# Final scaling and residual add of a gated hybrid decoder layer: prompt output turned on TensorE, one VectorE operation per block

## The edit

The prompt's gated output is turned from features on partitions to tokens on partitions: TensorE transposes it in eight blocks of 128 tokens by 512 features, four 128 x 128 transposes each, into PSUM banks. The input of the prompt and its output have tokens on partitions too (`x_tok`, `y_tok`), so a token's reciprocal is one scalar per partition. VectorE does one operation per block, (block times scalar) plus input, in place in the input buffer. The sums of squares of the prompt are formed with the squares as the stationary operand, two columns of output; the eight sample tokens keep the old layout, in ten columns altogether, and are scaled and added by two small operations. GpSimd has no part in it any more. The input is fetched by two transfers, the prompt's and the samples'.

```diff
-Y_DVE, Y_POOL = ((0, 2), (2, 5), (5, 8), (8, 10), (10, 11)), ((11, 14), (14, 16))
+
+Y_BLOCKS = ((0, 0), (0, 1), (0, 2), (1, 0), (1, 1), (1, 2), (0, 3), (1, 3))
...
-        x_late = raw[:, :, :].rearrange("p s n -> p (s n)")[:, 0:KT * NT].rearrange("p (k t) -> p k t", k=KT)
+        x_late = raw[:, 0:2, :]
+        xs_late = raw[:, 2, 0:KT * TS].rearrange("p (k t) -> p k t", k=KT)
+        Y_BANK = [TR, TV, SC, O1, ST, P[0], P[1], TR]
...
             sp.wait_ge(lo_ready, 136)
-            sp.dma_start(x_late, xT).then_inc(x_again, 16)
-            for q in range(len(Y_DVE)):
-                if q in (2, 4):
-                    sp.wait_ge(y_ready_p, q // 2)
-                    k0, k1 = Y_POOL[q // 2 - 1]
-                    sp.dma_start(yT[:, k0:k1, :], ya_out[:, k0:k1, :]).then_inc(y_out, 16)
-                sp.wait_ge(y_ready, q + 1)
-                k0, k1 = Y_DVE[q]
-                sp.dma_start(yT[:, k0:k1, :], ya_out[:, k0:k1, :]).then_inc(y_out, 16)
-            sp.wait_ge(y_out, 16 * (len(Y_DVE) + len(Y_POOL)))
+            sp.dma_start(x_late, x_tok).then_inc(x_again, 16)
+            sp.dma_start(xs_late, xT[:, :, TP:NT]).then_inc(x_again, 16)
+            for i, (c, q) in enumerate(Y_BLOCKS):
+                sp.wait_ge(y_ready, i + 1)
+                sp.dma_start(y_tok[:, c, 512 * q:512 * q + 512], x_late[:, c, 512 * q:512 * q + 512]).then_inc(y_out, 16)
+                if i == 2:
+                    sp.wait_ge(ys_ready, 1)
+                    sp.dma_start(y_smp, xs_late).then_inc(y_out, 16)
+            sp.wait_ge(y_out, 16 * (len(Y_BLOCKS) + 1))
...
+            def sum_squares(squares, first):
+
+
+                for c in range(2):
+                    pe.matmul(O0[:, c:c + 1], squares[:, 128 * c:128 * c + 128], ones[:, 0:1], start=(first and c == 0),
+                              stop=not first, skip_group_check=True)
+                return pe.matmul(O0[:, 2:2 + TS], ones[:, :], squares[:, TP:NT], start=False, stop=not first,
+                                 skip_group_check=True)
+
+            def turn(i):
+
+                c, q = Y_BLOCKS[i]
+                for t in range(4):
+                    n = 4 * q + t
+                    mm = pe.transpose(Y_BANK[i][:, 128 * t:128 * t + 128], ya_out[:, n, 128 * c:128 * c + 128], ident[:, :])
+                mm.then_inc(turned, 1)
+
             pe.wait_ge(out_acc, KT - 1)
-            pe.matmul(O0[:, 0:NT], ones[:, :], sig_b[:, :], start=True, stop=False)
+            sum_squares(sig_b, True)
+            pe.wait_ge(gate_ready, 8)
+            pe.wait_ge(out_gated, 2 * KT - 2)
+            turn(0)
             pe.wait_ge(last_sq, 1)
-            pe.matmul(O0[:, 0:NT], ones[:, :], m_f[:, :], start=False, stop=True).then_inc(out_ms, 1)
+            sum_squares(m_f, False).then_inc(out_ms, 1)
+            for i in range(1, 5):
+                turn(i)
+            pe.wait_ge(taken, 129 + KT - 2)
+            turn(5)
+            pe.wait_ge(out_gated, 2 * KT)
+            pe.wait_ge(taken, 129 + KT - 1)
+            turn(6)
+            pe.wait_ge(y_ready, 1)
+            turn(7)
...
-            act.activation(sig_a[:, :], O0[:, 0:NT], ACT.Sqrt, bias=eps_t[:, :], scale=1.0 / D_MODEL).then_inc(out_std, 1)
+            act.activation(std_t[:, :], O0[:, 0:2 + TS], ACT.Sqrt, bias=eps_t[:, :], scale=1.0 / D_MODEL).then_inc(out_std, 1)
...
-            pool.wait_ge(out_rstd, 1)
-            pool.wait_ge(out_gated, 2 * KT)
-            pool.wait_ge(x_again, 16)
-            for q, (k0, k1) in enumerate(Y_POOL):
-                y = ya_out[:, k0:k1, :]
-                pool.tensor_tensor(y, y, yb_out[:, :].unsqueeze(1).to_broadcast([128, k1 - k0, NT]), ALU.mult).then_inc(y_scaled_p, 1)
-                pool.wait_ge(y_scaled_p, q + 1)
-                pool.tensor_tensor(y, y, x_late[:, k0:k1, :], ALU.add).then_inc(y_ready_p, 1)
...
-            dve.reciprocal(yb_out[:, :], sig_a[:, :]).then_inc(out_rstd, 1)
+            dve.reciprocal(rstd_t[:, :], std_t[:, :]).then_inc(out_rstd, 1)
             dve.wait_ge(out_rstd, 1)
             dve.wait_ge(out_gated, 2 * KT)
-            dve.wait_ge(x_again, 16)
-
-            for q, (k0, k1) in enumerate(Y_DVE):
-                y = ya_out[:, k0:k1, :]
-                dve.tensor_tensor(y, y, yb_out[:, :].unsqueeze(1).to_broadcast([128, k1 - k0, NT]), ALU.mult).then_inc(y_scaled, 1)
-                dve.wait_ge(y_scaled, q + 1)
-                dve.tensor_tensor(y, y, x_late[:, k0:k1, :], ALU.add).then_inc(y_ready, 1)
+            dve.wait_ge(x_again, 32)
+
+            def finish(i):
+                c, q = Y_BLOCKS[i]
+                dve.wait_ge(turned, i + 1)
+                y = x_late[:, c, 512 * q:512 * q + 512]
+                dve.scalar_tensor_tensor(out=y, in0=Y_BANK[i][:, :], scalar=rstd_t[:, c:c + 1], in1=y,
+                                         op0=ALU.mult, op1=ALU.add).then_inc(y_ready, 1)
...
+            for i in range(2):
+                finish(i)
+            ys = ya_out[:, :, TP:NT]
+            dve.tensor_tensor(ys, ys, rstd_t[:, 2:2 + TS].unsqueeze(1).to_broadcast([128, KT, TS]), ALU.mult).then_inc(y_scaled, 1)
+            finish(2)
+            dve.wait_ge(y_scaled, 1)
+            dve.tensor_tensor(xs_late, ys, xs_late, ALU.add).then_inc(ys_ready, 1)
+            for i in range(3, 8):
+                finish(i)
...
+        "x_tok": A(x_prompt)[0].reshape(2, 128, D_MODEL).transpose(1, 0, 2),
...
-    outputs = {"yT": (128, KT, NT), "npool_p": (128, 8, POOL_BUF), "npool_s": (4, 128, 2, TS, POOL_BUF),
+    outputs = {"y_tok": (128, 2, D_MODEL), "y_smp": (128, KT, TS), "npool_p": (128, 8, POOL_BUF), "npool_s": (4, 128, 2, TS, POOL_BUF),
```

More of the change, by code:

```diff
@@ L66, in outs, with build @@
     return i + 1 if i < 64 else (64 + 2 * (i - 63) if i < 72 else i + 9)
-def build(nc, stream, ada0, ada1, xT, cT, vec, headc, trig, ident_in, sel_in, cnt_in, poolw, spool,
-          sret, yT, npool_p, npool_s, nret_p, nret_s, v_dram):
+def build(nc, stream, ada0, ada1, xT, x_tok, cT, vec, headc, trig, ident_in, sel_in, cnt_in, poolw, spool,
+          sret, y_tok, y_smp, npool_p, npool_s, nret_p, nret_s, v_dram):
     f32, f32r = mybir.dt.float32, mybir.dt.float32r
@@ L160, in build @@
         m_f = sb("m_f", [128, NT], f32, late)
+        std_t = sb("std_t", [128, 2 + TS], f32, late)
+        rstd_t = sb("rstd_t", [128, 2 + TS], f32, late)
         late.close()
@@ L211, in build @@
             sem("out_sq"), sem("out_acc"), sem("out_gated"), sem("last_sq"), sem("out_ms"), sem("out_std"), sem("out_rstd"))
-        x_again, y_scaled, y_ready, y_out = sem("x_again"), sem("y_scaled"), sem("y_ready"), sem("y_out")
-        y_scaled_p, y_ready_p = sem("y_scaled_p"), sem("y_ready_p")
+        x_again, turned, y_scaled, y_ready, y_out = sem("x_again"), sem("turned"), sem("y_scaled"), sem("y_ready"), sem("y_out")
+        ys_ready = sem("ys_ready")
         EARLY_HI = [w_hi[:, 0, :], w_hi[:, 1, :], w_hi[:, 2, :], unit3_hi[:, :], unit4[:, 0, :]]
@@ L1351 @@
     r = run_bass_kernel_spmd(nc, [arrays], core_ids=[0]).results[0]
-    y = r["yT"].transpose(2, 1, 0).reshape(NT, D_MODEL)
-    return (y[:TP].reshape(1, TP, D_MODEL), y[TP:].reshape(TS, 1, D_MODEL),
+    return (r["y_tok"].transpose(1, 0, 2).reshape(1, TP, D_MODEL),
+            r["y_smp"].transpose(2, 1, 0).reshape(TS, 1, D_MODEL),
             r["npool_p"].transpose(2, 1, 0).reshape(1, 1, POOL_BUF, D_POOL),
```

## The computation

```python
m   = g_a * ya + g_b * yb                 # merged branches, (T, 2048)
o   = m @ w_out                           # (T, 2048)
o   = o * rsqrt(mean(o * o, -1) + 1e-6) * g_post
y   = x + gate * o                        # x is the layer's input
```

## Baseline

| what | value |
|---|---|
| time, median of 3 runs | 981.5 us (979.96 to 982.07) |
| span of the profiled execution | 980.5 us |
| TensorE (PE) busy | 927.9 us, 95% |
| VectorE (DVE) busy | 527.5 us, 54% |
| ScalarE (ACT) busy | 420.0 us, 43% |
| GpSimd (POOL) busy | 63.2 us, 6% |
| chain that ended last, by engine | PE 85%, DVE 6%, DMA 6%, ACT 1% |

### Its profile

The page is one execution under the profiler, slowest core; times in us unless marked ns, Lnnn a source line. Parts: engine busy times, 40 slices in busy tenths (PEclk is TensorE's granted clock), DMA queues, the critical chain, the costliest instruction groups (busy, mean ns, idle before and its releaser), DMA issues.

```text
span 980.5 us, 19166 instructions
## 1 busy us (share of the span) xinstructions
PE 927.9 (95%) x7814; PEld 876.2 (89%) x7814; DVE 527.5 (54%) x689; ACT 420.0 (43%) x527; POOL 63.2 (6%) x42
## 2 busy tenths in 40 slices
PE   3778999999999999999999999999999999999992
PEld 1345999999999999999999999999999999999992
DVE  5422476666766667667545434444444444546556
ACT  3211565464654656545334443333333333343320
POOL 0000001101011010112220000000000000000003
PEclk9677999999999999999999999999999999999996
DMA  9999668576485765865555566565566566444434
GB/s 374 406 365 422 269 243 298 184 284 237 176 295 183 298 224 178 302 234 193 193 193 179 197 234 257 202 228 223 217 230 229 204 228 253 171 172 172 173 99 163
DMA packets 38502, 229.95 MB, mean 235 GB/s; under 512 B 6720, under 2 KB 10176, under 8 KB 11584
## 3 DMA queue, kind: packets, MB, share of 16 engines
q1 hardware_dynamic: 38464, 229.39, 62.7%
HBM read 217.16 MB, written 12.22 MB: 234 GB/s over the span
## 4 chain that ended last, share of the span: by engine, by line
PE 85%; DVE 6%; DMA 6%; ACT 1%; issue 1%; SPq 0%; DVEq 0%; ACTq 0%
PE bank L379 26%; PE bank L380 25%; PE bank L381 25%; DMA ada_ring<-ada 5%; PE bank L362 3%; DVE s_t L1032 2%; DVE w_lo L938 2%; PE bank L568 1%; PE bank L505 1%; PE bank L371 1%; DMA sel<-sel_in 1%; DVE ya_out L1262 1%; PE bank L530 1%; DVE ya_out L1260 1%; PE bank L506 0%
## 5 line engine op out<-in xcount | busy, mean ns | idle before, releaser
L379 PE MATMUL bank<-h_hi,w_hi 128*128 128x264 f32 x1504 | 434.9, 289 | 2.7 <-DVE w_lo L938 2.4
L380 PE MATMUL bank<-h_lo,w_hi 128*128 128x264 f32 x1504 | 427.7, 284 | 0.0
L381 PE MATMUL bank<-h_hi,w_lo 128*128 128x264 f32 x1488 | 422.8, 284 | 0.0
L938 DVE TENSOR_TENSOR w_lo<-raw,w_hi 128x2048 fp32r<-128x2048 f32 x133 | 304.3, 2289 | 181.4 <-PE bank L381 179.4
L379 PEld LDWEIGHTS bank<-h_hi,w_hi 128*128 128x128 f32 x1504 | 284.6, 189 | 11.0 <-DVE w_lo L938 5.8
L380 PEld LDWEIGHTS bank<-h_lo,w_hi 128*128 128x128 f32 x1504 | 284.8, 189 | 0.3
L381 PEld LDWEIGHTS bank<-h_hi,w_lo 128*128 128x128 f32 x1488 | 280.3, 188 | 0.0
L634 ACT ACTIVATE w_hi<-raw 128x2048 fp32r<-128x2048 f32 x134 | 256.1, 1912 | 16.9 <-PE bank L381 15.0
L362 PE MATMUL bank<-ada_ring,cpad 128*32 128x256 f32 x512 | 44.4, 488 | 31.3 <-DMA ada_ring<-ada 31.3
L379 PE MATMUL bank<-yb_hi,w_hi 128*128 128x264 f32 x256 | 73.5, 287 | 0.0
L379 PE MATMUL bank<-m_hi,w_hi 128*128 128x264 f32 x256 | 72.8, 284 | 0.0
(11 more groups left out here) (175 smaller groups left out, 909.2 us busy)
## 6 DMA issues: line engine op xcount, KB each, us to landing
raw<-stream SPq DMA_DIRECT2D x136, 1024.0 KB, 4.9
ada_ring<-ada SPq DMA_DIRECT2D x32, 1024.0 KB, 10.0
gate_ring<-ada SPq DMA_DIRECT2D x16, 1024.0 KB, 7.9
s_t<-sret SPq DMA_DIRECT2D x8, 1024.0 KB, 4.9
v_all<-v_dram SPq DMA_DIRECT2D x8, 1024.0 KB, 6.8
nret_s<-s_t SPq DMA_DIRECT2D x8, 1024.0 KB, 8.2
x_t<-xT SPq DMA_DIRECT2D x1, 2112.0 KB, 7.8
raw<-xT SPq DMA_DIRECT2D x1, 2112.0 KB, 7.6
```

The lines of the kernel that those rows point to most:

```text
L379: pe.matmul(out, wh[:, cols], hi[:, k, :], start=(k == 0), stop=False)
L380: pe.matmul(out, wh[:, cols], lo[:, k, :], start=False, stop=False)
L381: mm = pe.matmul(out, wl[:, cols], hi[:, k, :], start=False, stop=(k == depth - 1))
L938: dve.tensor_tensor(lo, raw[:, c % 3, :], hi.bitcast(f32), ALU.subtract).then_inc(lo_ready, 1)
```

## A guess before measuring

The serial tail behind the last weight product was taken to bound the kernel: scale near 964.0, VectorE until 970.5, store 3 us, 973.5 (gain 7 us); less 1 us for the samples' input, gain 6 us: 975.5 us, range 973.5 to 978.5.

## On the chip

Faster: a run takes 0.93% less time than it did.

The kernel after takes 972.32 us (median of 4 runs, 969.32 to 973.57); the kernel before 981.73 us (median of 4 runs, 979.96 to 982.07). The ratio is 0.9907, 95% interval 0.9888 to 0.9927: a gain of about 9.1 us by the ratio (9.4 by the two medians), between 7.2 and 11.0. The profiled execution's span is 970.6 us, against 980.5 us.

What follows compares the result with a forecast made beforehand.

Steps and rivals of the forecast that it cites:

- what ends the kernel: Tail after the last weight product: a serial chain of sums, square root, reciprocal, scaling and adding, last store; only this changes.
- turned blocks would not hold VectorE up: Tail: TensorE delivers a turned block every 0.57 us, against about 0.72 us for each VectorE operation.
- VectorE's stage: Scaling and adding in the tail: eight operations of about 0.72 us, 5.8 us, plus 0.6 us for samples, ending at 970.5.
- the narrow reciprocal: Tail, before scaling: square root and reciprocal over ten columns take about 0.5 us; the old reciprocal over 264 took 1.80 us.
- the allowance for the samples' input: VectorE's wait for the separate samples load: it lands at 963.5 to 966, so 1 us of the gain is lost.
- The price of a piece: Input load: at most 59 ns per piece for the old load's 2048 pieces; small ones a third to two thirds.
- the added TensorE work: Tail start: sums of about 0.85 us each and one turned block between them; second sum at 963.4, 0.8 us later than before.
- the last store: End of the kernel: the last 256 KB store takes 3 us to the end, giving 973.5.

## Review

### Why the prediction named the right stretch and gave too little for it

The prediction was 975.5 us with a range of 973.5 to 978.5; the measured 972.32 us lies 1.2 us below the range, and the gain is 9.1 us where 6.0 were forecast.

**Main cause of the measured gain.** One VectorE operation per turned block replaces two passes shared with GpSimd, on a path where VectorE then waited for nothing else: its last stage fell from 12.71 to 5.77 us, 6.94 of the 8.45 us by which the tail got shorter in the traces. Most of that is the halved number of passes. With the kernel after split back into two operations per block, the stage took 11.59 us, twice as long, and the kernel 978.65 us. The rest of it is GpSimd's absence: with the old layout and both passes, but VectorE alone, the stage took 10.72 us, 1.99 less than with GpSimd's help, and the kernel 978.54 us against 981.21 for the kernel before. The other 4.95 us lie between that and the 5.77 us of the kernel after.

**Right: what ends the kernel.** The prediction took the tail for a serial chain behind the last weight product, and said that turned blocks would not hold VectorE up. In the trace 28 transposes took 3.12 us, while VectorE's stage took 5.77 us without a gap.

**Right: the narrow reciprocal counts in full.** It went from 1.81 to 0.23 us; the prediction had 0.5 us for it and the square root together, and they took 0.53. With 264 columns put back in the kernel after, the first block started 3.80 us behind the last weight product in place of 2.22.

**Wrong, and the largest miss: the allowance for the samples' input.** The step said that 2048 pieces of 32 bytes, behind the prompt's 2 MB, would land 2.1 to 4.6 us later than the old load had (963.5 to 966 us against 961.4) and cost VectorE about 1 us. Counted from the first issue, both loads were there after 8.77 us (952.38 to 961.15) and the old one after 7.6: 1.2 us more. The scale was ready 1.0 us later still, at 962.17 us, so this wait was never the last to end, and its cost was zero. The price of a piece had a false premise: the step took the old load for 2048 pieces too and got 59 ns for each, but the old load moved in 128 packets of 16.5 KB, so its time says nothing of small pieces. The trace records 9 ns for each packet of 32 bytes, where the step assumed 20 to 39.

**Mis-sized: VectorE's stage.** Forecast 6.5 us (its terms, 5.8 and 0.6, give 6.4), measured 5.77. Operations were counted at about 0.72 us each, a length read off a row; but the next operation starts before the trace ends the last one, and the pace was 0.66 us. The two operations for the samples took 0.20 us each of the chain, not 0.6 together. This is 0.7 us.

**Mis-sized: the added TensorE work.** The prediction put each of the two sums, six sets of weights at 0.14 us, at 0.85 us and had the scale ready 1.0 us earlier than before. Here too a recorded length was taken for a pace: four such weight loads, 0.142 us each, take 0.47 us together in the trace of the kernel before. Each sum took 0.57 to 0.58 us, the block between them 0.49, and the scale came 1.36 us earlier: 0.4 us. The 0.49 us of that block lie on the path: the last tile's squares, which the second sum needs, were ready at 960.40 us, and the first sum ended at 960.54. Turned behind the second sum, the block might cost nothing; no run tried it.

**Mis-sized: the last store.** 3 us to the end were counted, 2.64 passed: 0.4 us.

These four, 1.0, 0.7, 0.4 and 0.4 us, are the 2.5 us between the tail that was forecast and the tail in the trace. The remaining 0.6 us between the trace's 8.45 us and the measured 9.1 us lie inside the interval of 7.2 to 11.0 us and need no cause: the last weight product, which the change does not touch, ended between 957.56 and 961.42 us in the five traces.

### What to carry to other kernels

In a serial tail, count the passes of the engine that works there and ask whether another layout lets one instruction do two of them: turned so that the factor is one scalar per partition, multiply and add cost what either costs alone (0.66 us against 0.67 and 0.69), and the turning can be hidden: here seven of eight blocks were turned while other engines worked, and only the one between the two sums stood on the path, for 0.49 us. Size a row of back-to-back operations by the distance of their starts, not by their durations. Before pricing a load by its pieces, look up in how many packets it moved. Before giving a second engine a share of the last work, time the first engine alone.

### What was not expected of the hardware

GpSimd's share made the stage longer than no share at all. This is from the timeline of the kernel before, VectorE and GpSimd only: start, duration, operation. Beside the first of GpSimd's operations VectorE ran an addition over 528 elements, from 965.74 to 967.98 us.

```profile
965.00 0.71 DVE L1260 TENSOR_TENSOR ya_out<-ya_out,yb_out 128x528 f32<-128x528 f32 x1
965.04 2.37 POOL L918 TENSOR_TENSOR ya_out<-ya_out,yb_out 128x792 f32<-128x792 f32 x1 [450.23 <-DVE yb_out L1253]
...
967.49 2.20 POOL L920 TENSOR_TENSOR ya_out<-ya_out,raw 128x792 f32<-128x792 f32 x1
967.90 2.63 DVE L1260 TENSOR_TENSOR ya_out<-ya_out,yb_out 128x792 f32<-128x792 f32 x1
...
969.65 2.03 POOL L918 TENSOR_TENSOR ya_out<-ya_out,yb_out 128x528 f32<-128x528 f32 x1
970.57 1.96 DVE L1262 TENSOR_TENSOR ya_out<-ya_out,raw 128x792 f32<-128x792 f32 x1
971.76 1.92 POOL L920 TENSOR_TENSOR ya_out<-ya_out,raw 128x528 f32<-128x528 f32 x1
972.45 2.07 DVE L1260 TENSOR_TENSOR ya_out<-ya_out,yb_out 128x792 f32<-128x792 f32 x1
```

GpSimd's four operations end at 967.41, 969.69, 971.68 and 973.68 us. The VectorE pass that overlaps each ends 0.57 us later in the first case (528 elements, 0.71 us alone) and 0.84 to 0.85 us later in the others (792 elements, 0.98 us alone): as if each had been held until GpSimd was through and had then run in nearly its own time. It is the same the other way round: counted from the end of the VectorE pass before it (965.71, 967.98, 970.53 and 972.53 us), GpSimd's operations took 1.70, 1.71, 1.15 and 1.15 us, in proportion to their 792 and 528 elements. So the engines seem to have taken turns, and the stage of 12.71 us is a sum: 5.71 us of GpSimd's turns and 7.00 us of VectorE's. The Trainium skill, "SBUF — State Buffer", section "Who interferes with whom", says that a VectorE instruction with two SBUF inputs contends with a GpSimd instruction that reads SBUF, that the ports they share are an exclusive lock, and that the order of issue decides who blocks. The trace agrees as far as these ends show it, though GpSimd's recorded spans are rough. With GpSimd silent, VectorE's eleven tiles and the five others took 10.72 us together in place of 12.71.

Scaling alone from PSUM ran no faster than scaling and adding together: 0.67 and 0.66 us per 512 columns, so the second input of the combined operation cost nothing here. The Trainium skill, "VectorE: DVE Perf Modes", section "Why PSUM operands drop a tier", says that an fp32 operand in PSUM keeps VectorE at its basic rate. The trace agrees as far as those two numbers go.

The small load was cheap: with 2048 pieces of 32 bytes issued 0.37 us behind 2 MB, everything had landed 8.77 us after the first issue, against 7.6 us for one load of the same bytes in 128 packets. The 1.2 us more are about 9 ns for each of the 128 pieces that fall to one of sixteen DMA engines, an estimate that takes them as evenly spread; 9 ns is also the length that the trace records for each small packet.
